# Reordering the token and weight preparation around a Strassen-like MLP up-projection

## The edit

1. ScalarE writes `xg` within the last projection slab of the attention: tiles 0 to 5 behind their high parts, tiles 6 and 7 behind the last squares. Before, all eight came behind everything else.
2. ScalarE no longer computes the norm factor before chunk 0. It copies the mean squares out of PSUM before the first relu, and takes the logarithm and exponential behind the last hidden tiles of chunk 0.
3. The token sums are made in the order T1, T2, T3, T4. VectorE computes their low parts (`token_low`) behind the weight work of the first seven-product slab instead of directly behind the sums; the GpSimd signal for that slab counts only the weights' low part, and TensorE waits within the slab for each token low part it needs.
4. In later chunks, the weight sums of the next chunk's first slab come before the third x update (`onto_x`) instead of behind it, those of its second slab all come before the part sums, and the fourth x update is moved behind the second slab's weight work.
5. In the very last slab each scaling is followed at once by its addition.

```diff
@@ -31,7 +31,7 @@
 NTB = TP // P
 W4 = ("A11", "A12", "S4", "A22")
 WX = ("S1", "S2", "S3")
-TJ = ("T1", "T3", "T2", "T4")
+TJ = ("T1", "T2", "T3", "T4")
 PAST = 1024
 RET_H = 4
 S5_TILES = 16
@@ -583,7 +583,7 @@
                     h_, l_ = half_block(whi, whx, n, name), half_block(wlo, wlx, n, name)
                     ins = pool.tensor_tensor(l_, raw_block(n, name), h_.bitcast(F32), ALU.subtract)
                 ins.then_inc(S("slab_hi"), 4)
-                pool.wait_ge(S("mlp_low"), count_at(low + 1, 4, a))
+                pool.wait_ge(S("mlp_low"), count_at(low - 3 if a is None and k == 0 else low + 1, 4, a))
                 pool.wait_ge(S("slab_hi"), count_at(n // 2 * 8 + 4 * (n % 2) + 4, 32, a))
                 pool.sem_inc(S("slab_split"), 1)
 
@@ -1064,7 +1064,7 @@
                 for j, name in enumerate(TJ):
                     half[name] = (th[:, j], tl[:, j])
 
-                def seven(i, at_, a):
+                def seven(i, at_, a, tokens=False):
                     g, n = g0 + 8 * at_ + i, n0 + 8 * at_ + i
                     k = SEVEN * l + 4 * at_ + i - PLAIN_UP
                     slab_start(n, a)
@@ -1073,6 +1073,8 @@
                     def product(b, left, right, part=False):
                         w = [half_block(x_, y_, n, left).rearrange("p (k c) -> p k c", k=4) for x_, y_ in ((whi, whx), (wlo, wlx))]
                         rh, rl = half[right]
+                        if tokens and right in TJ:
+                            pe.wait_ge(S("mlp_low"), (4 + SEVEN) * l + 1 + max(2, TJ.index(right) + 1))
                         for kk in range(4):
                             for wi, r in ((0, rh), (0, rl), (1, rh)):
                                 ins = pe.matmul(bank(g, b)[:, 0:HALF], w[wi][:, kk, :], r[:, kk, :],
@@ -1103,9 +1105,7 @@
                         elif first and i < PLAIN_UP:
                             project(g0 + i, n0 + i, xnh, xnl)
                         else:
-                            if first and i == PLAIN_UP:
-                                pe.wait_ge(S("mlp_low"), (4 + SEVEN) * l + 4)
-                            seven(i, at, tn)
+                            seven(i, at, tn, tokens=first and i == PLAIN_UP)
                     for i in range(4):
                         def hid(kk):
                             pe.wait_ge(S("hidden_ready"), base + (16 * l + kk // 2 + 1))
@@ -1623,8 +1623,17 @@
             def before_projection(i, gain):
                 squares(i, range(6))
                 high(i, gain, range(6))
+                if i in (2, 5):
+                    gained(i, gain, range(6))
                 high(i, gain, range(6, 8))
                 squares(i, range(6, 8))
+                if i in (2, 5):
+                    gained(i, gain, range(6, 8))
+
+            def gained(i, gain, kks):
+
+                for kk in kks:
+                    act.activation(xg[:, kk, :], x[:, kk, :], ACT.Copy, scale=col(gain, kk)).then_inc(S("mlp_act"), 1)
 
             def mlp(l):
 
@@ -1650,6 +1659,12 @@
                         j = 8 * c + i if a is None else i
                         if weights:
                             weights_raw(j + 1, a, ("A11", "A12"))
+                        if c == 0 and i == 1:
+                            g = GR["mlp", l, 0, "up", 0]
+                            group_ready(act, g)
+                            ch.mark(act.activation(rs[:].rearrange("p (b t) -> p b t", b=3),
+                                                   psum[:, 4 * (g % 2):4 * (g % 2) + 3, HALF:HALF + NW], ACT.Copy))
+                            ch.sync()
                         if i:
                             hidden_relu(j - 1, a)
                         if weights:
@@ -1666,6 +1681,10 @@
                             weights_sum(j + 1, a, (2, 3))
                     hidden_relu(j, a)
                     hidden_high(j, a)
+                    if c == 0:
+                        ch.mark(act.activation(rs[:], rs[:], ACT.Ln, bias=epst[:]))
+                        ch.sync()
+                        act.activation(rs[:], rs[:], ACT.Exp, scale=-1.0).then_inc(S("rstd_ready"), 1)
                     if more:
                         weights_raw(j + 5, a, ("A11", "A12", "A22"))
                         weights_sum(j + 5, a, (0, 1, 2, 3))
@@ -1685,13 +1704,9 @@
                         act.wait_ge(S("mlp_added"), count_at((4 + 4 * SEVEN) * l + 4 + 4 * k + j + 1, 16, a))
                         act.activation(half_block(whi, whx, n, name), raw_block(n, name), ACT.Copy).then_inc(S("mlp_hi"), 1)
 
-                for kk in range(DT):
-                    act.activation(xg[:, kk, :], x[:, kk, :], ACT.Copy,
-                                   scale=col(f"mlp{l}", kk)).then_inc(S("mlp_act"), 1)
                 for j in range(4):
                     act.wait_ge(S("mlp_added"), (4 + 4 * SEVEN) * l + j + 1)
                     act.activation(th[:, j], tf[:, j], ACT.Copy).then_inc(S("mlp_act"), 1)
-                norm_rstd(3 * l + 2, power=2)
                 chunk(0)
                 with act.Fori(1, 3) as a:
                     chunk(1, a)
@@ -2560,11 +2575,13 @@
                     for j, name in enumerate(TJ):
                         part[name] = tf[:, j]
                     v.wait_ge(S("mlp_act"), 44 * l + 8)
-                    for name, a_, b_ in (("T1", "B12", "B11"), ("T3", "B22", "B12"), ("T2", "B22", "T1"), ("T4", "B21", "T2")):
+                    for name, a_, b_ in (("T1", "B12", "B11"), ("T2", "B22", "T1"), ("T3", "B22", "B12"), ("T4", "B21", "T2")):
                         ch.mark(tt(part[name], part[a_], part[b_], SUB), S("mlp_added"))
+
+                def token_low():
                     for j, name in enumerate(TJ):
                         v.wait_ge(S("mlp_act"), 44 * l + 8 + j + 1)
-                        tt(tl[:, j], part[name], th[:, j].bitcast(F32), SUB).then_inc(S("mlp_low"), 1)
+                        tt(tl[:, j], tf[:, j], th[:, j].bitcast(F32), SUB).then_inc(S("mlp_low"), 1)
 
                 def weight_sums(i, a=None, which=("S3", "S1", "S2", "S4")):
                     n = n0 + i
@@ -2639,29 +2656,35 @@
                             weight_sums(j + i + 1, a, ("S3",))
                         if i:
                             hidden_square(j + i - 1, a)
+                        if next_seven and not i:
+                            weight_sums(j + i + 1, a, ("S1", "S2", "S4"))
                         if seven:
                             part_sum(j + i, a, 0)
-                        if next_seven:
+                        if next_seven and i:
                             weight_sums(j + i + 1, a, ("S1",))
                         if seven:
                             part_sum(j + i, a, 1)
-                        if next_seven:
+                        if next_seven and i:
                             weight_sums(j + i + 1, a, ("S2", "S4"))
                         if i:
                             hidden_low(j + i - 1, a)
                         if next_seven:
                             weight_low(j + i + 1, a)
+                        if c and i == 0:
+                            onto_x(j - 1, a)
+                        if (c, i) == (0, PLAIN_UP - 1):
+                            token_low()
                     hidden_sum(j + 3, a, True)
                     hidden_square(j + 3, a)
                     hidden_low(j + 3, a)
 
                 def downs(c, a=None):
                     j = 8 * c + 4 if a is None else 4
-                    for i in range(4):
-                        if i == 3:
+                    for i in range(3):
+                        if i == 2:
                             weight_sums(j + 4, a)
-                            weight_low(j + 4, a)
                         onto_x(j + i, a)
+                    weight_low(j + 4, a)
 
                 token_parts()
                 ups(0)
@@ -2703,9 +2726,7 @@
                         scaled(0)
                         group_ready(v, g)
                     for m in range(2):
-                        ch.mark(tt(bank(g, 2 * m + b)[:, 0:HALF], bank(g, 2 * m + b)[:, 0:HALF], RS[b], MUL))
-                    for m in range(2):
-                        ch.sync()
+                        step(lambda: tt(bank(g, 2 * m + b)[:, 0:HALF], bank(g, 2 * m + b)[:, 0:HALF], RS[b], MUL))
                         xx = x[:, 6 + m, t0:t1]
                         ch.mark(tt(xx, xx, bank(g, 2 * m + b)[:, 0:HALF], ADD), S("x_mlp"))
```

## The computation

```python
def rmsnorm(x, g):
    xf = x.astype(jnp.float32)
    y = xf * lax.rsqrt(jnp.mean(xf * xf, axis=-1, keepdims=True) + EPS)
    return (y * g.astype(jnp.float32)).astype(x.dtype)

def squared_relu_mlp(xn, w_up, w_down):
    h = jax.nn.relu(xn @ w_up)
    return (h * h) @ w_down
...
        x = x + cross_attend(rmsnorm(x, p['norm_cross'][l]), mem_k[l], mem_v[l], p['x_wq'][l], p['x_wo'][l])
        x = x + squared_relu_mlp(rmsnorm(x, p['norm_mlp'][l]), p['mlp_w_up'][l], p['mlp_w_down'][l])
```

## The kernel as it stood

| | before |
|---|---|
| time, median of 3 runs | 2194.22 us (2192.07 to 2195.37) |
| profiled execution: time / span | 2195.05 us / 2193.3 us |
| PE (TensorE matmul) busy | 2121.2 us (97%) |
| DVE (VectorE) busy | 1303.8 us (59%) |
| ACT (ScalarE) busy | 639.8 us (29%) |
| POOL (GpSimd) busy | 1273.1 us (58%) |
| granted TensorE clock, mean | 0.99 |

### One profiled run, no edit

How to read it: one execution, slowest core, us unless ns; L and a number is a source line. 1 busy time by engine, 2 the same in 40 slices (tenths; PEclk the granted TensorE clock), 3 DMA queues, 4 the chain that set the end, 5 groups by cost and what they waited for, 6 DMA issues and landing times.

```text
span 2193.3 us, 38984 instructions
## 1 busy us (share of the span) xinstructions
PE 2121.2 (97%) x15551; PEld 1994.9 (91%) x15551; DVE 1303.8 (59%) x1881; ACT 639.8 (29%) x1092; POOL 1273.1 (58%) x1220
## 2 busy tenths in 40 slices
PE   9989999999899999999999999999999989999997
PEld 9988789989899999999999996677699989999997
DVE  6888884455545646575557644863754373736363
ACT  6224541323422314220201213422322251413132
POOL 7675666526566666766657652333554456666673
PEclk9999999999999999999999999999999999999999
DMA  6224235212222222224433324543231122222221
GB/s 220 78 87 145 102 138 209 78 36 81 77 78 84 80 87 83 91 106 148 156 150 121 145 98 154 208 156 118 101 143 70 39 78 78 80 94 79 92 82 59
DMA packets 41825, 236.11 MB, mean 108 GB/s; under 512 B 4673, under 2 KB 10049, under 8 KB 16585
## 3 DMA queue, kind: packets, MB, share of 16 engines
q1 hardware_dynamic: 24512, 157.57, 20.4%
q10 hardware_dynamic: 17160, 76.38, 9.2%
HBM read 200.05 MB, written 33.89 MB: 107 GB/s over the span
## 4 chain that ended last, share of the span: by engine, by line
PE 74%; DVE 15%; issue 4%; ACT 3%; POOL 2%; DMA 1%; DVEq 0%; ACTq 0%; POOLq 0%
PE psum L718 50%; PE psum L752 10%; PE psum L1078 9%; PE psum L738 3%; DVE xc L2747 1%; DVE wsx L2578 1%; DVE psum L2615 1%; DVE hl L2620 1%; DVE xnl L2918 1%; PE psum L768 1%; DVE xnl L2033 1%; DVE wsx L2576 1%; DVE wlo L2587 1%; DVE wsx L2580 1%; DVE xnl L2266 1%
## 5 line engine op out<-in xcount | busy, mean ns | idle before, releaser
L552 POOL TENSOR_TENSOR wlo<-raw,whi 128x512 fp32r<-128x512 f32 (+1 forms) x444 | 508.6, 1161 | 93.8 <-ACT whi L1424 71.2
L545 POOL TENSOR_SCALAR whi<-raw 128x512 fp32r<-128x512 f32 x272 | 212.6, 782 | 406.2 <-PE psum L718 303.2
L718 PE MATMUL psum<-xnh,whi 128*128 128x288 f32 (+1 forms) x1888 | 417.6, 297 | 13.1 <-ACTq L218 3.5
L718 PE MATMUL psum<-xnh,wlo 128*128 128x288 f32 (+1 forms) x1888 | 413.0, 295 | 0.0
L718 PE MATMUL psum<-xnl,whi 128*128 128x288 f32 (+1 forms) x1888 | 412.9, 295 | 0.0
L718 PEld LDWEIGHTS psum<-xnh,whi 128*128 128x128 f32 x1888 | 308.8, 189 | 20.4 <-issue 11.6
L718 PEld LDWEIGHTS psum<-xnl,whi 128*128 128x128 f32 x1888 | 308.4, 189 | 0.0
L718 PEld LDWEIGHTS psum<-xnh,wlo 128*128 128x128 f32 x1888 | 308.2, 189 | 0.0
L718 PE MATMUL psum<-hl,whi 128*128 128x288 f32 x992 | 212.9, 296 | 0.0
L718 PE MATMUL psum<-hh,wlo 128*128 128x288 f32 x992 | 211.0, 293 | 0.0
L718 PE MATMUL psum<-hh,whi 128*128 128x288 f32 x992 | 209.9, 293 | 0.0
(11 more groups left out here) (511 smaller groups left out, 4549.6 us busy)
## 6 DMA issues: line engine op xcount, KB each, us to landing
raw<-in_w SPq DMA_DIRECT2D x145, 1024.0 KB, 4.8
C<-in_C ACTq DMA_DIRECT2D x4, 1024.0 KB, 5.3
o_cp<-mvt ACTq DMA_DIRECT2D x4, 1024.0 KB, 6.3
o_cs<-C ACTq DMA_DIRECT2D x4, 1024.0 KB, 5.8
t_xc<-xc ACTq DMA_DIRECT2D x3, 1152.0 KB, 6.7
t_z<-mv ACTq DMA_DIRECT2D x3, 1152.0 KB, 4.9
t_q<-mq ACTq DMA_DIRECT2D x3, 1152.0 KB, 4.2
t_k<-mk ACTq DMA_DIRECT2D x3, 1152.0 KB, 4.2
```

The lines of the kernel that those rows point to most:

```text
L545: pool.tensor_scalar(whi[:, s, c], raw[:, s, c], 1.0, 1.0, ALU.mult, ALU.mult).then_inc(S("slab_hi"), 1)
L552: ins = pool.tensor_tensor(wlo[:, s, c], raw[:, s, c], whi[:, s, c].bitcast(F32), ALU.subtract)
L718: ins = pe.matmul(bank(g, 2 * m + b)[:, 0:t1 - t0], W[wi][:, kk, m0 + m, :], r[:, kk, t0:t1], start=(at_first and wi == 0 and r is rh), st ...
```

## Expected

TensorE, busy for 97% of the span, was taken as the bound, so only its waits could be won back. 7.6 us at the MLP starts plus 5 us in later chunks made 12.6 us: 2181.6 us, range 2174 to 2189.

## Timing with the edit

Change in run time: +0.23%.

The changed kernel is a little slower, not faster: 2199.51 us against 2195.15 us (medians of 20 runs each, measured together), a ratio of 1.0023 with a 95% interval of 1.0016 to 1.0030, so 3.5 to 6.6 us more. Forecast were 2181.6 us and a range of 2174 to 2189.

The account below looks back on a forecast made before the run.

Parts of the forecast that it names:

- the wait that was to go: Later chunks: the 2.2 us wait before chunk two's second slab goes, with two of 0.2 us, both layers: 5 us.
- the third slab came earlier: MLP start: first relu 4.3 us before 555.22, last weight piece ready about 560.4, TensorE waiting about 1.5 us.
- the wait for T2's low part: First seven-product slab: TensorE waits 1 us more for this token low part.
- the price of the four low parts: MLP start: 5.4 us of VectorE; next slab's sums start near 566, as before, and that slab is ready near 575.
- The whole win of a layer: MLP start: each layer wins about 3.8 us, not the full 8.7; two layers 7.6 us.
- The prediction's way to a slower kernel: Late bank release, stalling low parts: 2 us in each of six chunks, 3 each layer, against 5 won: 2207 us; chance 0.03.
- keep their waits: Later chunks: the third and fourth slabs wait as before, while the second slab's wait goes.

## Review

### Why the prediction was wrong

**The main cause.** The forecast was a win of 12.6 us: 7.6 at the two starts of the MLP (a start runs from the second plain up slab to the first down slab) and 5 in the up slabs of the later chunks. The starts won nothing (88.5 us against 87.7 before), and the six later up phases lost (292.4 against 290.0). At the starts ScalarE's relief did bring the third slab, the first with seven products, forward by 3.5 us, but VectorE spent it again: the four low parts of the token sums, moved behind the third slab's weights, ran beside GpSimd, took 7.35 us instead of 5.17, and stood in front of all that the fourth slab and the running products need. With them cut to 8 of 1152 elements and all else left as changed, the kernel took 2185.26 us, 0.9955 of the kernel before, and each start 38.7 us instead of 44.9 and 43.5. That test takes the low parts away altogether; with them whole but put back in front of the third slab's weights, the starts took 86.7 us (87.7 in a second kernel with the same program at the start), so 0 to 1.0 us less than before the change: GpSimd, started earlier by ScalarE, slowed the low parts to 7.35 us there too.

In the later chunks the win of 5 us turned into a loss because the wait that was to go was exchanged for one for freed banks and for longer waits at the third slabs (below).

The measured slowdown itself, 0.23%, is small and has two parts: putting the chunk order back alone gave a ratio of 1.0007 instead of 1.0023, putting the low parts back alone 1.0013, and both together 1.0001. So the chunk order costs 0.12 to 0.16% and the late low parts 0.06 to 0.10%, steps that are near the width of their intervals. The traces agree in direction: the six up phases took 290.0, 291.4 and 290.9 us in the three kernels with the old order, and 292.4, 292.0 and 292.4 in the three that have all of the new one.

**Right: the third slab came earlier.** With xg and the norm factor off ScalarE's path, the first relu was to start 4.3 us sooner and the third slab's last weight piece to be ready at 560.4 us. The relu came 3.2 us sooner and the piece was ready at 561.20, 3.5 us sooner, although this trace runs 0.5 us late by then. TensorE's wait for this slab fell from 6.0 to 1.9 us (1.5 forecast), and the wait for T2's low part was 0.6 us (1 forecast).

**Wrong: the price of the four low parts.** This is the step that failed at the starts. The four low parts were priced at 5.4 us, close to the 5.17 us that they took where GpSimd rested, and the fourth slab was to be ready near 575 us behind them. Next to GpSimd's three operations they took 7.35 us, and the first sum behind them 1.78 us instead of 0.69. The fourth slab's sums began at 568.40 and not near 566, and its first matmul came at 578.63, where 575 had been forecast and 578.6 computed for the kernel before. The whole win of a layer went there (put at 3.8 us; 578.6 less 575 is 3.6). An estimate from these rows: 2.2 us on the low parts and 1.1 us on the sum behind them are 3.3 us of the 3.6, so most of the miss is the slowing by GpSimd. No run shows it by itself, as none keeps the low parts whole and has GpSimd rest beside them. The chain of the changed kernel's trace (start us, us, what) shows the order of VectorE's work; the first low part runs on to 562.47, under the row that says issue:

```profile
561.12 0.67 DVE tl L2584
561.79 0.60 issue
562.39 6.08 DVE tl L2584 x3
568.47 1.72 DVE wsx L2593
...
570.33 1.38 DVE psum L2632
...
571.92 0.47 DVE cp L2624
```

**Wrong: a wait that the sum left out.** The last line above is the part sum that reads out the bank of the second product. The sixth product may not overwrite that bank before the sum is done, and the sum is queued behind the low parts, a weight sum and the hidden square. TensorE stood 2.06 us for it. The low parts were priced for the slab behind them and for the one product that reads them, but in the sum not for the other consumers of VectorE's queue. The prediction's way to a slower kernel did name it (low parts that stall later products, 3 us in each layer); the forecast gave it nothing.

**Half clock.** The kernel before had its first 24 seven-product matmuls at granted clock 0.50 behind the 6.0 us wait. After, the windows (length, busy us of PE, PEld, DVE, ACT, POOL, then PEclk, DMA share, GB/s) read so for the fourth slab of layer 0 and of layer 1:

```profile
578.60:581.60 3.00, 2.97 (x12) 2.97 (x13) 1.71 (x4) 1.13 (x1) 2.09 (x3) 0.50 0.64 169
1821.70:1824.70 3.00, 2.92 (x22) 2.93 (x23) 1.74 (x3) 1.13 (x2) 2.25 (x3) 1.00 0.61 164
```

Four shorter waits still bring the clock down to 1.2 GHz in one layer and not in the other. That is 1.4 us of difference between two starts with the same waits (44.9 and 43.5), and it blurs every comparison of single starts. The later chunks have it too: the kernel before ran at half clock behind the 2.46 us gap in chunk 2 of layer 1 (50.5 us) and not in layer 0 (49.1 us).

**Wrong: the later chunks.** The forecast let the waits before the second slabs go (2.2 us in chunk 2, and two of 0.2 us) and left those of the third and fourth slabs as they were: 5 us. In chunk 2 the second slab's wait did shrink (from 2.46 to 1.0 us between two matmuls). But in chunks 1 and 3 it grew from 0.5 to 1.0 and 1.15 us. What is waited for is new: GpSimd was ready at 652.45, PE had started its last matmul of the slab at 653.07, and the deferred x update, in a timeline of VectorE and TensorE, freed the banks at 653.96:

```profile
651.22 1.35 DVE L2644 TENSOR_TENSOR psum<-psum,rs 128x1152 f32<-128x1152 f32 x1
652.61 1.35 DVE L2646 TENSOR_TENSOR x<-x,psum 128x1152 f32<-128x1152 f32 x1
...
653.07 0.29 PE L1080 MATMUL psum<-xnh,wlo 128*128 128x288 f32 x1
654.07 0.40 PE L1080 MATMUL psum<-xnh,whi 128*128 128x288 f32 x1 [0.71 <-DVEq L218]
```

With that update cut to 8 of 288 columns the wait was gone in all six chunks and the up phases took 288.0 us. The prediction's way to a slower kernel named this mechanism; it was priced there at 2 us a chunk, where it costs 0.9 to 1.0, and in the forecast at nothing. The early start of the sums bought little besides: bunched, they run beside GpSimd, and the last three take 1.72, 1.56 and 1.55 us where the old order had 0.77, 0.89 and 0.69. The first one began 3.1 us sooner after the slab's start, the weights were ready 1.0 us sooner (10.4 us behind that start instead of 11.4), and the banks were free at 11.9 us. And the slabs are coupled: in chunk 2 of the kernel before the third slab waited only 0.3 us in layer 0 and not at all in layer 1, since the second had been late; after, it waits 1.5 to 1.6 us. Subtracting the second slab's wait while the third and fourth "keep their waits", with nothing for the banks, was the false step.

**Not settled.** The traces place 3.2 us of the 3.5 to 6.6 us in the starts and the later up phases. The rest of the program, which the change touches only in the last projection slab, at the end of chunk 0 and in the very last slab, varied from 1804.6 to 1808.9 us over the eight traces, so the remainder can't be placed.

### What to carry to other kernels

Work that is moved behind a late consumer does not leave the engine: follow that engine's queue to every semaphore it serves until the queue is slack again, bank releases included, and price the moved work beside the engines that will then be running, not by its duration in the old place. In a pipeline where each slab's preparation starts at the slab before, a wait removed at one slab lets the next arrive earlier and wait more; sum the whole phase, not the one row. Where two engines take turns at a shared path, handing one of them its work earlier can slow the other.

### What the runs showed of the hardware

- VectorE and GpSimd operations that each read two SBUF tensors hardly overlap: 5.17 and 3.80 us alone, 8.5 us side by side. Where both engines had such operations all the time, one on either engine took 2.35 to 2.45 us; alone they take 1.35 and 1.30 us, 2.65 together. With one input in PSUM the VectorE operation kept its 1.36 us. The Trainium skill, page "SBUF — State Buffer", section "Who interferes with whom", calls the pair of ports that the two engines share an exclusive lock. The trace agrees, but for the half us of 9.0 that overlapped.
- A faster ScalarE made VectorE slower: with the norm factor gone, GpSimd got its operands earlier and ran into the token low parts, which took 7.35 us instead of 5.17, and the kernel with only that part of the change took 2195.92 us against 2195.16.
- After waits of the same lengths the granted clock was 0.50 for some 3 us in one layer and 1.00 in the other, 1.4 us apart. A single gap of 2.46 us between two matmuls can be enough for it: behind it in chunk 2 the kernel before had a mean clock of 1.00 over 5 us in layer 0 and of 0.66 in layer 1.
